# Weight pieces fetched four at a time, and a new order for TensorE's first work, in a one-layer encoder block on eight cores

**Trace summary.** One profiled execution on the slowest core, in us unless ns is written; L12 is line 12 of the kernel. 1 busy time (PEld: TensorE's weight loads), 2 busy tenths in 40 slices (PEclk: granted clock), 3 DMA queues, 4 the chain that ended last, 5 costly groups with the idle time before them and its releaser, 6 DMA issues.

```text
span 237.5 us, 2820 instructions; the slowest of 8 cores (234.7 to 237.5 us)
## 1 busy us (share of the span) xinstructions
PE 212.8 (90%) x1225; PEld 116.4 (49%) x1225; DVE 28.0 (12%) x60; ACT 31.6 (13%) x78; POOL 8.1 (3%) x24
## 2 busy tenths in 40 slices
PE   4706999999999999999999978959999999999791
PEld 1306985558874443363333313235555556566541
DVE  0202401400024100200000141030000000000002
ACT  2303110010015011213100000010311111110000
POOL 1100100600000000000000000010000000000000
PEclk9999988888888888888888886877888889999996
DMA  6999999999999999999999999999999999999941
GB/s 160 294 305 361 338 341 342 331 364 334 341 352 331 323 323 335 352 339 346 313 333 308 339 345 345 341 345 334 345 345 334 348 337 351 323 351 275 329 178 44
DMA packets 11967, 75.85 MB, mean 319 GB/s; under 512 B 1585, under 2 KB 1713, under 8 KB 3377
## 3 DMA queue, kind: packets, MB, share of 16 engines
q1 hardware_dynamic: 11440, 75.37, 94.7%
q10 hardware_dynamic: 514, 0.29, 0.5%
HBM read 75.39 MB, written 0.26 MB: 319 GB/s over the span
## 4 chain that ended last, share of the span: by engine, by line
PE 56%; issue 32%; DMA 7%; DVE 2%; ACTq 1%; POOL 0%; ACT 0%; POOLq 0%; DVEq 0%
PE z L507 28%; PE s L568 7%; PE u L559 7%; DMA small<-in_smalls 7%; PE z L520 5%; PE s L605 3%; PE t L550 1%; PE u L679 1%; PE s L637 1%; DVE x_own L467 1%; PE u L623 1%; PE u L647 0%; PE s L623 0%; PE s L662 0%; PE s L656 0%
## 5 line engine op out<-in xcount | busy, mean ns | idle before, releaser
L507 PE MATMUL z<-raw,hT 128*64 128x256 f32 x352 | 47.3, 429 | 0.4 <-DVE hT L480 0.4
L507 PE MATMUL z<-raw,xT 128*64 128x512 f32 (+1 forms) x160 | 39.6, 651 | 0.0
L507 PEld LDWEIGHTS z<-raw,hT 128*64 128x64 f32 x352 | 27.1, 154 | 17.0 <-issue 3.2
L507 PEld LDWEIGHTS z<-raw,xT 128*64 128x64 f32 x160 | 12.4, 156 | 22.0 <-issue 20.5
L717 PE MATMUL s<-raw,fT 128*64 128x256 f32 x176 | 20.7, 383 | 1.6 <-DMA raw<-in_weights 1.4
L559 PE MATMUL u<-memT,raw 128*128 128x256 f32 x64 | 17.3, 438 | 0.0
L568 PE MATMUL s<-raw,memT 128*128 128x512 f32 x32 | 17.3, 703 | 0.0
L717 PEld LDWEIGHTS s<-raw,fT 128*64 128x64 f32 x176 | 12.7, 136 | 9.2 <-issue 3.0
L559 PEld LDWEIGHTS u<-memT,raw 128*128 128x128 f32 x64 | 14.0, 222 | 3.4 <-issue 1.0
L605 PE MATMUL s<-taps,hot 128*64 128x32 f32 x128 | 6.5, 283 | 9.2 <-DVE xT L360 9.2
L520 PE MATMUL z<-raw,xT 128*128 128x256 f32 x48 | 11.9, 411 | 0.0
(11 more groups left out here) (133 smaller groups left out, 114.8 us busy)
## 6 DMA issues: line engine op xcount, KB each, us to landing
raw<-in_weights SPq DMA_DIRECT2D x67, 1024.0 KB, 23.6
raw<-in_weights SPq DMA_DIRECT2D x4, 512.0 KB, 29.9
mem_rows<-in_mem SPq DMA_DIRECT2D x1, 1024.0 KB, 18.4
raw<-in_weights SPq DMA_DIRECT2D x4, 256.0 KB, 19.3
x_rows<-in_x SPq DMA_DIRECT2D x1, 512.0 KB, 4.7
map_w<-in_w_map SPq DMA_DIRECT2D x1, 256.0 KB, 22.9
result<-x_own SPq DMA_DIRECT2D x1, 128.0 KB, 2.5
result<-x_own ACTq DMA_DIRECT2D x1, 128.0 KB, 2.8
```

Source lines behind the costliest of these rows:

```text
L507: ins = pe.matmul(dst[CHUNK * b:CHUNK * b + CHUNK, :], rows, w[:, at + size * b:at + size * b + size], start=first, stop=last)
```

**Old kernel.**

| what | value |
|---|---|
| time, three runs | 239.8, 240.36, 242.88 us (median 240.36) |
| the profiled execution's own time, and its slowest core's span | 239.35 us, 237.5 us |
| spans of the eight cores | 234.7 to 237.5 us |
| granted TensorE clock, mean over the span | 0.979 and 0.973 on cores 0 and 1, 0.853 to 0.859 on the others |
| busy on the slowest core (core 2): TensorE, VectorE, ScalarE, GpSimd | 212.8, 28.0, 31.6, 8.1 us |
| TensorE busy on core 0 | 188.5 us |
| moved by DMA on each core | 75.85 MB, mean 319 GB/s on core 2 |
| DMA packets | 11967, of them 3377 under 8 KB |
| weight pieces, issue to landing | 1024 KB each, median 23.6 us on core 2, 32.2 us on core 0 |

**Reference program.**

```python
h = rms_norm(x, norm_mix_pre[l])
z = h @ w_in[l]
qa, ka, va, qx, pin, gl = jnp.split(z, cut, axis=-1)
oa = window_attention(qa, ka, va, rel_bias, attn_sinks[l])   # 16 heads, keys of two chunks of 64, T5 bias
ya = oa @ w_branch_a[l]
mk, mv = jnp.split(rms_norm(mem, norm_mem[l]) @ w_mem_kv[l], 2, axis=-1)
yx = memory_attention(qx, mk, mv) @ w_branch_x[l]            # 4 heads, 256 memory tokens
yp = multiscale_pool(pin, w_pool_map[l], pool_scale[l]) @ w_branch_p[l]
merged = gates[:, :, 0] * ya + gates[:, :, 1] * yx + gates[:, :, 2] * yp
x = x + rms_norm(merged @ w_out[l], norm_mix_post[l])
h = rms_norm(x, norm_ffn_pre[l])
f = (jax.nn.silu(h @ w_ffn_gate[l]) * (h @ w_ffn_up[l])) @ w_ffn_down[l]
x = x + rms_norm(f, norm_ffn_post[l])
```

**Patch.** Pieces 0 to 3 are still loaded singly. Pieces 4 to 63 come as 15 loads of 4 pieces: the host lays four pieces side by side, so that each of the 128 partitions receives one row of 32768 bytes into four neighbouring slots. Such a load waits until all four of its slots are free, and has one semaphore, so that all four pieces arrive together. Pieces 64 to 69 are loaded as before. ScalarE issues the load of `small` first among its four. TensorE takes kv, pin0 and pin1 as soon as x is scaled, and makes the biases after them. ScalarE's squares of `mem` and VectorE's bias and `mem` normalisation move behind the copies that belong to kv and pin0.

```diff
+GROUP, SINGLES = 4, 4
+RUNS = [(p, 1) for p in range(SINGLES)]
+RUNS += [(p, GROUP) for p in range(SINGLES, WHOLE - GROUP + 1, GROUP)]
+RUNS += [(p, 1) for p in range(RUNS[-1][0] + GROUP, WHOLE)]
+ARRIVAL = {}
+for first, n in RUNS:
+    rounds = 1 + sum(f % SLOTS == first % SLOTS for f, _ in RUNS if f < first)
+    assert first % SLOTS + n <= SLOTS
+    ARRIVAL |= {first + i: (first % SLOTS, 16 * rounds) for i in range(n)}
...
-            def load_piece(p):
-                if p >= SLOTS:
-                    sp.wait_ge(piece_used, p - SLOTS + 1)
-                sp.dma_start(raw[p % SLOTS][:, :], weights[p]).then_inc(slot_in[p % SLOTS], 16)
+            def load_run(first, n):
+                if first + n > SLOTS:
+                    sp.wait_ge(piece_used, first + n - SLOTS)
+                at = first % SLOTS
+                rows = weights[P * first:P * (first + n), :].rearrange("(p n) c -> p (n c)", n=n)
+                sp.dma_start(slots[:, at:at + n, :].rearrange("p n c -> p (n c)"), rows).then_inc(slot_in[at], 16)
...
+            act.dma_start(small[:, :], smalls).then_inc(small_in, 16)
             act.dma_start(row_in[:, :], row).then_inc(row_read, 16)
             act.dma_start(hot[:, :], bucket_hot).then_inc(hot_in, 16)
             act.dma_start(taps[:, :, :], rel_taps.rearrange("p (t h) -> p t h", t=TAPS)).then_inc(taps_in, 16)
-            act.dma_start(small[:, :], smalls).then_inc(small_in, 16)
...
             def arrived(p):
-                pe.wait_ge(slot_in[p % SLOTS], 16 * (p // SLOTS + 1))
+                at, count = ARRIVAL[p]
+                pe.wait_ge(slot_in[at], count)
                 return raw[p % SLOTS]
...
+            pe.wait_ge(x_ready, 2)
+            both_rows("kv", KV)
+            both_rows("pin0", PIN)
+            turn("kv", rows_of("kv"), 1)
+            both_rows("pin1", PIN + 1)
+            turn("pin0", rows_of("pin0"), 2)
...
             pe.wait_ge(hot_in, 16)
             pe.wait_ge(taps_in, 16)
-            pe.wait_ge(x_ready, 2)
             for g in range(KEYS // TAPS):
...
             ins.then_inc(rel_made, 1)
-            both_rows("kv", KV)
-            both_rows("pin0", PIN)
-            turn("kv", rows_of("kv"), 1)
-            both_rows("pin1", PIN + 1)
-            turn("pin0", rows_of("pin0"), 2)
             wide("q", Q, 0, xT, KT)
```

More of the change, by code:

```diff
@@ L77, in sb @@
         return nc.alloc_sbuf_tensor_at(name, shape, F32, offset=offset)
-    raw = [sb(f"raw{i}", [P, PIECE]) for i in range(SLOTS)]
+    slots = sb("slots", [P, SLOTS, PIECE])
+    raw = [slots[:, i, :] for i in range(SLOTS)]
     x_rows = sb("x_rows", [P, D])
@@ L199, in _ @@
         def _(sp):
-            def load_piece(p):
-                if p >= SLOTS:
-                    sp.wait_ge(piece_used, p - SLOTS + 1)
-                sp.dma_start(raw[p % SLOTS][:, :], weights[p]).then_inc(slot_in[p % SLOTS], 16)
-            sp.dma_start(x_rows[:, :], x).then_inc(x_in, 16)
[L206 to L213, removed]
+            def load_run(first, n):
[4 more added lines that the diff above has]
+                sp.dma_start(slots[:, at:at + n, :].rearrange("p n c -> p (n c)"), rows).then_inc(slot_in[at], 16)
+            sp.dma_start(x_rows[:, :], x).then_inc(x_in, 16)
+            for first, n in RUNS:
+                load_run(first, n)
+                if first <= 2 < first + n:
+                    sp.dma_start(mem_rows[:, :, :], mem.rearrange("(m p) d -> p m d", p=P)).then_inc(mem_in, 16)
+                if first <= 4 < first + n:
+                    sp.dma_start(map_w[:, :, :], w_map.rearrange("p (g d) -> p g d", g=POOL_GROUPS)).then_inc(map_in, 16)
             for p in PARTS:
@@ L218, in _ @@
                     cols = slice(size * i, size * i + size)
-                    sp.dma_start(raw[p % SLOTS][:, cols], weights[p][:, cols]).then_inc(part_in[p, i], 16)
+                    sp.dma_start(raw[p % SLOTS][:, cols], weights[P * p:P * p + P, cols]).then_inc(part_in[p, i], 16)
             sp.wait_ge(result_ready, 1)
@@ L287, in _ @@
             ins.then_inc(own_ready, 1)
[L288 to L291, removed]
             act.wait_ge(gains_spread, 1)
@@ L298, in _ @@
             copy_rows("pin0", PIN + 1, 256)
+            act.wait_ge(mem_in, 16)
+            for m in range(MT):
+                ins = mean_square(mem_square[:, m, :], mem_rows[:, m, :], stats["mem_ms"][:, m:m + 1])
+            ins.then_inc(mem_squared, 1)
             copy_rows("pin1", PIN + 2, 256)
@@ L374, in _, with take_pin @@
                 gained(xT[:, 4 * h:4 * h + 4, :], s[:, h, :].rearrange("p (k r) -> p k r", k=4), G_PRE + 4 * h, P).then_inc(x_ready, 1)
+            def take_pin(i):
+                g = 2 * i
+                dve.wait_ge(turned, T_NUMBER[f"pin{i}"] + 1)
+                src = t_of(f"pin{i}")[:, 0:2 * P].rearrange("p (g b r) -> p g b r", g=2, b=2)
+                dve.tensor_copy(pinT[:, g:g + 2, HALO:], src[:, :, 0, :])
+                dve.tensor_copy(pinT[:, g:g + 2, 0:HALO], src[:, :, 1, CHUNK - HALO:]).then_inc(pin_ready, 1)
+            dve.wait_ge(turned, T_NUMBER["kv"] + 1)
+            dve.tensor_copy(kT[:, :], t_of("kv")[:, 0:KEYS]).then_inc(kT_ready, 1)
+            take_pin(0)
             dve.wait_ge(rel_made, 1)
@@ L387, in _ @@
             ins.then_inc(mem_normed, 1)
[L389 to L398, removed]
             take_pin(1)
@@ L806, in weight_pieces @@
     out += [last.transpose(1, 3, 0, 2, 4).reshape(P, PIECE)]
-    return np.ascontiguousarray(np.stack(out))
+    assert all(w.shape == (P, PIECE) for w in out)
+    runs = [np.stack(out[first:first + n], axis=1).reshape(P * n, PIECE) for first, n in RUNS]
+    return np.ascontiguousarray(np.concatenate(runs + out[WHOLE:]))
 def kernel(**inputs):
```

**Estimate beforehand.** It took DMA engines and TensorE as two close limits: 8 us gained on DMA, less 1 to 2 us at the end, and 5 us on low-clock cores. The smaller decides: 240.4 less 5 to 6 is 234.8 us, range 230 to 241.5.

**Effect.** New time over old: 1.014, so slower.

The kernel after the change took 242.81 us (median of 5 runs, 242.27 to 245.32) against 240.07 us before (median of 5 runs): a ratio of 1.014, 95% interval 1.0101 to 1.0179. It is slower, by about 3 us. In the lines of the profile PE is TensorE, PEld its weight loads, DVE VectorE, ACT ScalarE and POOL GpSimd.

The account below looks back on a forecast made before the run.

Parts of the forecast that it names:

- The counter-case that the prediction named itself: Whole kernel: 341 GB/s is the memory's limit, row length gives nothing, and coarse groups cost 2 us: 242 us.
- The slowest core gains only if both limits move: Whole kernel: DMA holds core 0, TensorE is busy throughout on low-clock core 2; the smaller gain decides, 5 to 6 us.
- A packet has a fixed cost, so longer rows raise 341 GB/s to about 355: Grouped weight loads: 20 to 25 ns saved on three rows of four; 62.9 MB take 177 us instead of 185.
- With `small` loaded first, kv starts at 12 us, which is worth 5 us to the cores of low clock: Start, TensorE: kv begins 7 to 8 us earlier; 2 to 3 us taken back for late pieces, leaving 5 us.
- Pieces in fours cost 1 to 2 us at the end, where TensorE works off a whole group late: End of the weight stream: grouped arrival costs 1 to 2 us, set against the 8 us DMA gain.

**Why the prediction was wrong.**

The prediction was 234.8 us, faster, with a range of 230 to 241.5; the measured 242.81 us lies above the range and on the other side. The counter-case that the prediction named itself, memory as the limit and coarse groups that cost 2 us, gave 242 us and came closest.

**The main cause.** Weight pieces that arrive in fours near the end leave TensorE ten pieces of work (60 to 69) without a pause when the last group lands, where single arrival left it seven with waits between them, and a clock under 1.00 in that stretch is then paid in full. With only pieces 48 to 63 in fours, and everything ahead of them single, the kernel was slower by 1.0% (0.6 to 1.4%), 2.4 us, as much as with all the groups. With short rows and free refilling, and only TensorE's wait made joint, it was slower by 0.5% (0.2 to 0.8%); with only the refilling made joint it was not slower (0.9973). So the joint arrival is the cause; how it comes to cost time is read from the traces. At a clock of 1.00 the ten pieces took 17.87 us, and the seven of the kernel before, with their waits, 17.9 us: no loss. They took 19.2 us after a wait of about 3 us, 20.6 us where the clock fell to 0.81 on the way, and 23.34 us at 0.50, 0.68 and 0.81 on the core that set the end of the profiled execution. The profiled executions with 19.2 and 20.6 us on the slowest core took 239.84 to 240.33 us, as long as the kernel before; the one with 23.34 us took 245.19. The slower executions with only the last four groups joined have no trace; for them the clock's part rests on the averages of core spans below.

**"The slowest core gains only if both limits move", TensorE and the DMA engines: right.** The DMA limit did not move. With single pieces and the new order of TensorE's first work the ratio was 1.0013, and TensorE of the slowest core waited 31.8 us for weights.

**"A packet has a fixed cost, so longer rows raise 341 GB/s to about 355": this is the step that failed first.** Packets fell from 11967 to 5486, and the stretches from 20 to 210 us still ran at 330 to 347 GB/s on all cores (331 to 345 before). The prediction took the fixed cost from a fall to 327 GB/s between 210 and 225 us. That stretch holds the last, narrower pieces, which the change left alone, and it reads 320 GB/s with the change on the same core; it said nothing on what rows of 8192 bytes would gain by growing. A share near 1 and a flat rate over very different packets point to the memory as the limit. The Trainium skill, HBM Reference, section Specifications (TRN2), puts the effective bandwidth of a core at about 358 GB/s when both cores of a pair stream; the 330 to 347 GB/s of these traces lie a little under such a ceiling. That the memory is the limit was argued, not shown by a run with half the cores idle.

**"With `small` loaded first, kv starts at 12 us, which is worth 5 us to the cores of low clock": right in its start, worth nothing.** The scaled x stood at 12.4 us and kv began at 12.45 us, for 12 predicted. The group of pieces 4 to 7 was there at 35.4 us, for 32. But the early start moved a limit that did not hold the end. In the kernel before, even the core that hardly seemed to wait for weights (1.9 us in all) ended right behind its last ones: its weight loads still waited for the last parts until 231.02 us, and the last matmul of the projection was done by 231.7. The prediction took so short a wait to mean that TensorE was the limit of this core; it meant that the two limits met at the end.

**"Pieces in fours cost 1 to 2 us at the end, where TensorE works off a whole group late": right that they cost time, mis-sized, and a term is missing.** It was 2.4 us where only the last four groups were joined. The work of the extra pieces is no cost at full clock; the clock, which the sum left out, is. On the core that set the end of the profiled execution, the granted clock after 3.6 us of waiting was 0.50 for 4 us, then 0.68 and 0.81, and TensorE finished 8 us after the bulk of the transfers. In the kernel before, no wait for weights after 200 us was longer than 1.9 us, and the clock stood at 1.00 on all cores from 200 to 230 us. Stretches at 0.50 stand behind the long waits; what holds other stretches at 0.81 no run shows. The Trainium skill, TensorE: Matmul & The Clock Gate, section HAM oscillation, describes bursts of matmuls that each start at the low clock after waiting for a DMA; the trace agrees, with 32 matmuls in 5.56 us after a wait of 9.62 us, where the clock was 0.50 at first, and in 3.67 us after one of 2.21 us. With single pieces a low clock cost almost nothing: two cores at 0.81 over the last 50 us ended with the others. With the last four groups joined, the core spans with a mean clock under 0.93 averaged 239.3 us and the others 236.7; in the kernel before both averaged 237.0. The match of 2.4 us with the 2.2 us that a count of three more pieces less 3.7 us of waits gives is luck.

**A second term that the sum lacked: landing times that spread.** The last group landed at 208.46 us on the fastest core of the profiled execution and at 214.21 us on the slowest, 5.8 us of the 9 us between their ends. Where only TensorE's wait was made joint, on the chip on which the kernel before takes 244.15 us, one core took 19.2 us for its ten pieces and still had a span of 243.5 us, as its last group landed at 218.5. No run shows what sets this spread.

**A gap in the transfers, seen but not shown to cost time.** On some cores at a clock of 0.81 TensorE frees slots late near 100 us, and a load that needs four free slots then starves the DMA engines: a share of 0.83 where it was 1.03 before, 1.6 us of transfer time in one profile of the change. That execution still took 239.84 us.

**What stays open.** With fours up to piece 47 alone the kernel was slower by 0.4% (0.1 to 0.7%), although its end was mended and the DMA share was 1.00 on all cores from 20 to 215 us. The change itself measured 1.014 (1.0101 to 1.0179) and later 1.0053 (1.0011 to 1.0095) against the same kernel before, so its own size varies more than either interval says. With short rows and the rest unaltered it was 1.0074; whether the row length has a part of its own can't be told from that.

**What to carry to other kernels.**

When the DMA engines set the end, count how much work is left when the last load lands: joining n pieces adds up to n - 1 of them. The waits between the last arrivals may pay for that work, as they did here at full clock, but then nothing is left to hide a lower clock, and longer waits, bunched ahead of each group, can themselves lower it. Join loads early if at all, and let them come singly well before the end. Fewer, longer packets bring nothing when the share is full and the rate doesn't respond to the packet size. And before a profile is taken for the loss, compare its own time with the median: three of the profiled executions here had ten pieces left and lost nothing.

**What was not expected of the hardware.**

The granted clock followed the order of the first work. With single pieces and kv ahead of the biases, no core in ten executions had a mean clock under 0.87, and the mean over all cores was 0.966; of the kernel before on the same chip, 146 of 240 core spans were under 0.87, mean 0.90. The time did not change (1.0013).

The change with its rows of 32768 bytes spread the cores: in 7 of its 11 executions the fastest core had a span of 232.3 to 234.2 us, and in the other four of 236.2 to 237.4. In 26 executions of the kernel before on such chips no core was under 234.7 us, and with short rows and the same groups none of 8 was under 235.2. Some cores finished sooner, and the time is that of the slowest. Why it came in some executions and not in others is open.
